# Projection operands laid out by token tile, weight parts loaded between tiles, expert results added to the residual rows in place

**Profiler page.** One profiled execution on the slowest core, in us unless ns is written; L12 is line 12 of the kernel. 1 busy time (PEld: TensorE's weight loads), 2 busy tenths in 40 slices (PEclk: granted clock), 3 DMA queues, 4 the chain that ended last, 5 costly groups with the idle time before them and its releaser, 6 DMA issues.

```text
span 706.0 us, 12494 instructions
## 1 busy us (share of the span) xinstructions
PE 659.5 (93%) x4448; PEld 444.6 (63%) x4448; DVE 396.6 (56%) x912; ACT 258.1 (37%) x484; POOL 246.2 (35%) x303
## 2 busy tenths in 40 slices
PE   3899999899999999999999989999999999999884
PEld 3777886786546666578887656555555555555431
DVE  3672699734975667637888687743232232322317
ACT  5625787632666776622112211111111111111123
POOL 5247375200935569920000122353322323132110
PEclk9999999999999999999999899999999999999997
DMA  7912211031042000063322899999999999999767
GB/s 238 253 32 66 60 33 29 1 127 31 0 182 117 1 3 1 2 239 134 135 90 92 343 378 413 418 413 413 416 417 416 416 416 419 412 418 413 292 255 297
DMA packets 50914, 155.87 MB, mean 221 GB/s; under 512 B 9508, under 2 KB 22948, under 8 KB 42672
## 3 DMA queue, kind: packets, MB, share of 16 engines
q1 hardware_dynamic: 42704, 136.32, 49.9%
q0 software_dynamic: 6432, 12.60, 4.7%
q10 hardware_dynamic: 1728, 6.29, 2.5%
HBM read 169.86 MB, written 19.92 MB: 269 GB/s over the span
## 4 chain that ended last, share of the span: by engine, by line
PE 71%; DVE 10%; DMA 6%; SPq 6%; issue 3%; ACT 2%; POOL 1%; POOLq 0%; ACTq 0%; DVEq 0%
PE bank L1069 14%; PE bank L798 10%; PE bank L976 9%; PE bank L1096 8%; PE bank L836 5%; PE bank L819 3%; DMA ring<-in_w_up 3%; SPq L489 3%; PE bank L1042 3%; PE bank L867 2%; PE bank L845 2%; SPq L497 2%; DVE tmp L1693 2%; PE bank L928 2%; PE bank L989 2%
## 5 line engine op out<-in xcount | busy, mean ns | idle before, releaser
L1069 PE MATMUL bank<-ring,tmp 128*64 128x256 f32 x896 | 99.5, 379 | 3.9 <-DMA ring<-in_w_up 3.1
L665 POOL DMA_INDIRECT expert_rows<-mix,row_now x40 | 41.0, 1026 | 161.6 <-ACT mix L1372 145.7
L1069 PEld LDWEIGHTS bank<-ring,tmp 128*64 128x64 f32 x896 | 65.5, 137 | 39.9 <-issue 9.6
L798 PE MATMUL bank<-u_high,w_high 128*128 128x256 f32 (+3 forms) x224 | 78.1, 348 | 4.9 <-DVE u_low L1630 3.1
L798 PE MATMUL bank<-u_high,w_low 128*128 128x256 f32 (+3 forms) x224 | 76.5, 342 | 0.0
L798 PE MATMUL bank<-u_low,w_high 128*128 128x256 f32 (+3 forms) x224 | 76.4, 341 | 0.0
L976 PE MATMUL bank<-ring_parts,mix_parts 128*128 128x512 f32 x240 | 64.8, 397 | 0.0
L655 POOL DMA_INDIRECT tmp<-xn_rows,idx_now x22 | 23.1, 1050 | 114.9 <-DVE idx_now L1470 97.6
L1902 DVE SCALAR_TENSOR_TENSOR rope<-rope,bank 64x256 f32<-64x256 f32 x40 | 16.6, 415 | 82.5 <-ACT rope L1365 81.5
L1365 ACT ACTIVATE rope<-bank 64x256 f32<-64x256 f32 x40 | 15.1, 378 | 129.9 <-PE bank L1069 125.5
L1372 ACT ACTIVATE mix<-bank,gate_now 128x512 f32<-128x512 f32 x40 | 27.5, 687 | 90.0 <-PE bank L1096 90.0
(11 more groups left out here) (319 smaller groups left out, 1253.7 us busy)
## 6 DMA issues: line engine op xcount, KB each, us to landing
ring<-in_w_up SPq DMA_DIRECT2D x28, 1024.0 KB
ring<-in_w_down SPq DMA_DIRECT2D x28, 1024.0 KB
ring<-in_w_gate SPq DMA_DIRECT2D x28, 1024.0 KB
mix<-in_w_gate SPq DMA_DIRECT2D x12, 1024.0 KB, 14.0
mix<-in_w_up SPq DMA_DIRECT2D x12, 1024.0 KB, 17.6
mix<-in_w_down SPq DMA_DIRECT2D x12, 1024.0 KB, 20.2
ring<-in_w_in SPq DMA_DIRECT2D x13, 512.0 KB, 4.2
ring<-expert_rows SPq DMA_DIRECT2D x12, 512.0 KB, 8.8
```

The costliest lines, as they stand in the source:

```text
L665: po.indirect_dma_start(ys_d.rearrange("r (t n) -> (r t) n", t=2), bass.IndirectOffsetOnAxis(row_now[:, 2 * j + q:2 * j + q + 1], 0), ysb[ ...
L798: last = pe.matmul(psum[u % ZB][0:m, 0:tn], w[:, t % W_RING, k, 0:m], x[:, k, t0:t0 + tn], start=(k == 0 and p == 0), stop=(k == DC - 1 an ...
L1069: last = pe.matmul(psum[q][t * WB:(t + 1) * WB, 0:F], xT[:, j, c, q * WB:(q + 1) * WB], w[:, (t * DC + c) * F:(t * DC + c + 1) * F], start ...
```

**Old kernel.**

- time, median of 3 runs: 706.21 us (705.41 to 706.7)
- span of the profiled execution: 706.0 us
- TensorE busy: 659.5 us (93%)
- VectorE busy: 396.6 us (56%)
- ScalarE busy: 258.1 us (37%)
- GpSimd busy: 246.2 us (35%)
- bytes moved by DMA: 155.87 MB
- chain that ended last: PE 71%, DVE 10%, DMA 6%, SP queue 6%

**Task.**

```python
mixed = jnp.concatenate([rmsnorm(att, att_out_norm), rmsnorm(lru, lru_out_norm)], axis=-1)
x = x + mixed @ w_out
x = x + hier_moe(rmsnorm(x, norm2), w_group, b_group, w_router, b_router, w_gate, w_up, w_down)
...
for e in range(N_EXPERTS):
    h = jax.nn.silu(t @ w_gate[e]) * (t @ w_up[e])
    out = out + gates[:, e:e + 1] * (h @ w_down[e]).astype(jnp.float32)
...
return rmsnorm(x, final_norm)
```

**Change tried.** The projection's operands are placed so that those of one token tile fill exactly one weight part of the two slots in `mix`; three of the weights' high parts go to a new buffer `w_more`, and the scratch for dynamic DMA is set to 4096. After each tile of the projection one part of slots 4 and 5 is loaded, and slot 1 is loaded whole ahead of the projection's end; before, the parts of slots 4 and 5 and two of slot 1 were loaded behind it. `expert_rows` goes: a scatter adds its rows onto `x2_rows`, and each scatter waits until the one before has landed, since a token's two rows now have the same destination. The tail reads six tiles of `x2_rows` and norms them; the loads of x2 ahead of the tail and the additions on TensorE and VectorE go. The row index of a block's second half is folded onto the 768 rows by one more VectorE operation.

```diff
         xn_d = nc.dram_tensor("xn_rows", [TOK, D], f32, kind="Internal").ap()
-        ys_d = nc.dram_tensor("expert_rows", [2 * TOK, D], f32, kind="Internal").ap()
         lead_d = nc.dram_tensor("lead_rows", [2, P], f32, kind="Internal").ap()
...
-        SPARE = LOWRANK + UPW + GG + TOK
-        W_HIGH = [(ring_parts, 0, 1), (ring_parts, D, 2), (mix_parts, SPARE, -1), (ring_parts, 3 * D, 5),
-                  (ring_parts, SLOT, 1), (ring_parts, SLOT + D, 2), (ring_parts, SLOT + 2 * D, 3), (ring_parts, 2 * D, 3)]
+        W_HIGH = [(ring_parts, 0, 1), (ring_parts, D, 2), (mix_parts, MIX_SLOTS * SLOT, -1), (ring_parts, 3 * D, 5),
+                  (w_more, 0, -1), (w_more, D, -1), (w_more, 2 * D, -1), (ring_parts, 2 * D, 3)]
         wo_high = [part[:, at:at + D] for part, at, _ in W_HIGH]
         wo_low = [ring_parts[:, 2 * SLOT + j * D:2 * SLOT + (j + 1) * D] for j in range(DC)]
-        gg_high = [part[:, at:at + TOK] for part, at in (
-            (mix_parts, SLOT), (mix_parts, SLOT + TOK), (mix_parts, LOWRANK + UPW + GG), (ring_parts, SLOT + LC * TOK))]
-        gg_low = [mix_parts[:, LOWRANK + UPW + c * TOK:LOWRANK + UPW + (c + 1) * TOK] for c in range(LC)]
-        at_low = [mix_parts[:, c * TOK:(c + 1) * TOK] for c in range(LC)]
-        at_high = mix_parts[:, LC * TOK:2 * LC * TOK].rearrange("p (c t) -> p c t", c=LC)
+        PART = DC * F
+        mixed = mix_parts[:, 0:NT * PART].rearrange("p (i k c n) -> p k c i n", i=NT, k=4, c=LC)
+        at_high, at_low, gg_high, gg_low = (mixed[:, k] for k in range(4))
         prob = softm[:, 0:2048].rearrange("p (b n) -> p b n", b=4)
...
         att_sq, att_sq1 = xb[:, 1, 0:TOK], xb[:, 2, 0:P]
+        branch = xb[:, :, 0:TOK].rearrange("p c (i n) -> p c i n", i=NT)
         xin = [tmp[:, 0:D], tmp[:, D:2 * D], tmp[:, 5 * D:6 * D], softm[:, 0:D], softm[:, D:2 * D], tmp[:, 0:D]]
...
-        fin_x = [xb[:].rearrange("p c n -> p (c n)")[:, i * D:(i + 1) * D] for i in range(3)] + \
-                [softm[:, i * D:(i + 1) * D] for i in range(2)] + [norm_row[:, 0:D]]
+        fin_x = [ring[:, i * D:(i + 1) * D] for i in range(NT)]
         fin_row = ring[:, 2 * SLOT + D:2 * SLOT + 2 * D]
-        FIN_BANKS = 4
-        fin_y = ring[:, 0:2 * NT * D].rearrange("p (k i n) -> p k i n", k=2, i=NT)
         fin_junk = ring[:, 2 * SLOT:2 * SLOT + D]
...
             load_part(0, ORDER[0], 2)
-            load_part(1, ORDER[1], 2)
-            for i in range(2, NT):
-                load_res(i)
-            sp.wait_ge(g("op"), 2 * NT)
-            for s in range(2):
-                for part in range(2):
-                    load_part(s, ORDER[s], part)
+            load_expert(1, ORDER[1])
+            for i in range(NT):
+                sp.wait_ge(g("op"), 2 * i + 2)
+                s = RING - MIX_SLOTS + i // 3
+                load_part(s, ORDER[s], i % 3)
+                if i + 2 < NT:
+                    load_res(i + 2)
+            for part in range(2):
+                load_part(0, ORDER[0], part)
...
             load_part(3, ORDER[3], 0)
-            for s in range(4, RING):
-                load_expert(s, ORDER[s])
             sp.wait_ge(g("ctl"), 1)
...
-            sp.wait_ge(g("x2st0"), 8 * NT)
-            sp.wait_ge(g("x2st1"), 8 * NT)
-            sp.wait_ge(g("x2n"), 2 * NT)
-            sp.wait_ge(g("tables"), 6)
             x2v = x2_d.rearrange("(i p) d -> i p d", p=P)
             pairs = sp.value_load(ctl[0:1, C_PAIRS:C_PAIRS + 1], min_val=NE // 2, max_val=NPC)
-            for i in range(NT):
-                if i % 2 == 1:
-                    sp.wait_ge(g("gu"), pairs * 2 + (i + 1) // 2)
-                sp.dma_start(fin_x[i], x2v[i]).then_inc(g("fx0"), 16)
...
+            sp.wait_ge(g("dn"), pairs * 2 + RING)
             sp.wait_ge(g("ys0"), pairs * 16 + 16)
             sp.wait_ge(g("ys1"), pairs * 16 + 16)
-            sp.wait_ge(g("dn"), pairs * 2 + RING)
             sp.sem_inc(g("load_go"), 1)
-            yv = ys_d.rearrange("(k i p) d -> k i p d", k=2, p=P)
             for i in range(NT):
-                for k in range(2):
-                    sp.dma_start(fin_y[:, k, i, :], yv[k, i]).then_inc(s_fy[i], 16)
+                sp.dma_start(fin_x[i], x2v[i]).then_inc(s_fy[i], 16)
...
             def split_branch(c):
-                if c == LC - 1:
-                    po.wait_ge(g("sc"), head_done(LC))
-                po.tensor_copy(gg_high[c], gg[:, c, :]).then_inc(g("ggh"), 1)
+                po.tensor_copy(gg_high[:, c], branch[:, c]).then_inc(g("ggh"), 1)
                 po.wait_ge(g("ggh"), c + 1)
-                po.tensor_tensor(gg_low[c], gg[:, c, :], gg_high[c].bitcast(f32), ALU.subtract).then_inc(g("ggl"), 1)
+                po.tensor_tensor(gg_low[:, c], branch[:, c], gg_high[:, c].bitcast(f32), ALU.subtract).then_inc(g("ggl"), 1)
             po.wait_ge(g("consts"), 16)
...
-            def spread(b, j, q):
-                po.wait_ge(g("ye"), b + 3)
+            def spread(pair, j, q):
+                po.wait_ge(g("ye"), pair * 2 + q + 3)
+                po.wait_ge(g(f"ys{1 - q}"), pair * 16 + 16 * (q + 1))
                 po.sem_inc(g("gather_go"), 1)
-                po.indirect_dma_start(ys_d.rearrange("r (t n) -> (r t) n", t=2),
+                po.indirect_dma_start(x2_d.rearrange("r (t n) -> (r t) n", t=2),
                                       bass.IndirectOffsetOnAxis(row_now[:, 2 * j + q:2 * j + q + 1], 0), ysb[:, q, :], None,
-                                      bounds_check=4 * TOK - 1, oob_is_err=False).then_inc(g(f"ys{q}"), 16)
+                                      bounds_check=2 * TOK - 1, oob_is_err=False,
+                                      compute_op=ALU.add).then_inc(g(f"ys{q}"), 16)
...
                             j = (1 - k) * LC + c
-                            high, low = (gg_high[c][:, t], gg_low[c][:, t]) if k == 0 else (at_high[:, c, t], at_low[c][:, t])
+                            high, low = (gg_high[:, c, i], gg_low[:, c, i]) if k == 0 else (at_high[:, c, i], at_low[:, c, i])
                             for p, (x, w) in enumerate(((high, wo_high[j]), (high, wo_low[j]), (low, wo_high[j]))):
...
-            pe.wait_ge(g("ctl"), 1)
-            pairs = pe.value_load(ctl[0:1, C_PAIRS:C_PAIRS + 1], min_val=NE // 2, max_val=NPC)
-            pe.wait_ge(g("hTe"), pairs * 2)
-            pe.wait_ge(g("ye"), pairs * 2 + 2)
-            pe.wait_ge(g("xT"), pairs * 2 + 2)
-            def residual(i):
-                if i >= FIN_BANKS:
-                    pe.wait_ge(g("fs"), 2 * (i - FIN_BANKS) + 2)
-                for half in range(2):
-                    pe.matmul(psum[2 * (i % FIN_BANKS) + half][:, :], ident, fin_x[i][:, half * 512:(half + 1) * 512],
-                              start=True, stop=False)
-            pe.wait_ge(g("fx0"), 16 * NT)
-            for i in range(FIN_BANKS):
-                residual(i)
-            for i in range(NT):
-                pe.wait_ge(s_fy[i], 32)
-                for half in range(2):
-                    last = pe.matmul(psum[2 * (i % FIN_BANKS) + half][:, :], ident,
-                                     fin_y[:, 0, i, half * 512:(half + 1) * 512], start=False, stop=True)
-                last.then_inc(g("fp"), 1)
-                if 1 <= i and i - 1 + FIN_BANKS < NT:
-                    residual(i - 1 + FIN_BANKS)
         @block.scalar
...
             for i in range(NT):
-                ac.wait_ge(g("fs"), 2 * i + 2)
+                ac.wait_ge(s_fy[i], 16)
                 link(ac.activation(fin_junk, fin_x[i], ACT.Square, accum_out=ssq3[:, i:i + 1]))
...
                                        op0=ALU.add, op1=ALU.add).then_inc(g("idx"), 1)
-            v.tensor_scalar(row_to[:, b0:b0 + n], psum[7][:, 0:n], 2.0, C("half2"), ALU.mult, ALU.add).then_inc(g("tables"), 1)
+            v.wait_ge(g("idx"), 2 * part + 4)
+            link(v.tensor_tensor(second[:, 0:n], second[:, 0:n], psum[7][:, 0:n], ALU.add))
+            v.tensor_scalar(row_to[:, b0:b0 + n], second[:, 0:n], 2.0, C("half2"), ALU.mult, ALU.add).then_inc(g("tables"), 1)
...
             v.wait_ge(g("frow"), 16)
-            v.wait_ge(g("fx0"), 16 * NT)
-            def add_rows(i):
-                v.wait_ge(s_fy[i], 32)
-                v.wait_ge(g("fp"), i + 1)
-                for half in range(2):
-                    cut = slice(half * 512, (half + 1) * 512)
-                    v.tensor_tensor(fin_x[i][:, cut], fin_y[:, 1, i, cut], psum[2 * (i % FIN_BANKS) + half][:, :],
-                                    ALU.add).then_inc(g("fs"), 1)
-            add_rows(0)
             for i in range(NT):
-                if i + 1 < NT:
-                    add_rows(i + 1)
                 v.wait_ge(g("fq"), i + 1)
...
     }
-    nc = bacc.Bacc("TRN2", target_bir_lowering=False, num_devices=1)
+    nc = bacc.Bacc("TRN2", target_bir_lowering=False, num_devices=1, dynamic_dma_scratch_size=4096)
     arrays, args = {}, []
```

(41 more changed lines are left out.)

**Outcome.** Slower: a run takes 7.8% more time than it did.

The changed kernel takes 761.25 us against 706.25 us, 1.0778 times as long (95% interval 1.0758 to 1.0798). The forecast was 695 us.

A forecast was written before the change was run, and what follows sets the result against it. The prediction took TensorE, never idle mid-stage while the DMA engines are full at 416 GB/s, to pace the expert stage at 12.35 us a pair. Early loads -3, tail -12, scatter chain +4 gave near 695 us, 685 to 716 in 8 of 10 cases.

The forecast's parts named there:

- About 3 us go: Near the expert stage's end: eight 1 MB parts loaded earlier cover TensorE's 3.1 us wait for weights, saving about 3 us.
- About 12 us go: In the tail: half the reads and no additions, saving 7.6 + 4.5, about 12 us of 28.5 us.
- 7.6 us for the loads: In the tail: twelve 0.5 MB loads need 15.1 us at 416 GB/s, six need 7.6 us, so 7.6 us go.
- 4.5 us for the additions: In the tail: additions estimated as a third of the other 13.4 us, so 4.5 us go.
- In turn they need at least 2 x 6.7 = 13.4 us per pair against 12.35: In the expert stage: two scatters in turn need at least 13.4 us per pair of blocks, against the pairs' 12.35 us.
- the gather in the same queue: In the scatter chain: this gather, or the read for the add, may lengthen the 13.4 us per pair; no size given.
- The buffers absorb about a pair of lag, and the latency should fall once the loads run out, so I charge 4 us: In the expert stage: buffers and later falling scatter latency limit the scatter chain's likeliest cost to 4 us.
- The other side that was named: In the expert stage: adding scatters take 8 to 9 us, pairs 17 us, TensorE waits, near 722 us; chance of slower 0.25.

**Why the prediction was wrong.**

**The main cause.** Each token has two expert rows, and the change adds both onto one row of x2, so every scatter waits until the one before has landed. While weights fill the DMA engines, an adding scatter lands 8.5 us after its issue (median, 495 to 637 us), and 0.8 us pass until the next is issued. Two of them make a pair of blocks 16.3 us long on average over the stage, where it was 12.8 us; in the stretch with the most load, from 509 to 684 us, ten pairs take 175 us, 17.5 us each, where TensorE needs 12.35 us. The chain of scatters, not TensorE, sets the end: the last landing came at 741 us instead of 676 us. Taking away both the wait and the add, with a tensor of its own for the second scatter of a pair, brought the kernel from 761.25 to 693.29 us.

**How that splits.** With plain scatters in turn the kernel took 723.24 us: the wait alone costs 30.0 us, with a landing of 6.8 us as before. With adding scatters whose pairs write two tensors, so that neither waits for the other, it took 710.14 us: the add alone costs 16.9 us, on another path. It takes more time of the DMA engines, weights come later, and TensorE waits 14.4 us for them, against 1.5 us with plain scatters; the rest of the 16.9 us is not accounted for. Together they cost 68.0 us, 21 us more than the sum, and the trace shows where the two meet: in turn the add's longer landing lies on the chain twice a pair; without the turn it is hidden. The mean step from scatter to scatter is 8.15 us with the add and 7.12 us without (277.5 us over 39 steps), which over 39 steps is 40 us; 723.24 to 761.25 is 38 us. With the two gains below the account closes: -3.5 for the loads, -9.9 for the tail and +68.0 are +54.6 us, and 55.0 us were measured.

**"About 3 us go" for the early loads: the size right, the place only in part.** With the loads and the layout alone the kernel took 703.19 us, 3.5 us under before. But TensorE's wait for weights near the end, which was to go whole, only fell from 3.1 to 1.5 us. In the two traces, 6.0 us apart, the larger part lies ahead of the pairs, which the prediction did not count: the first scatter starts at 419.2 instead of 423.7 us. No run shows why; the granted clock from 395 to 410 us differs too (1.00, before 0.89).

**"About 12 us go" in the tail: near, with the parts mis-sized.** From that kernel to the one with plain scatters without the turn is 9.9 us, and from the kernel before to the changed one the stretch from the last landing to the end fell from 30.0 to 20.6 us. The prediction added 7.6 us for the loads and 4.5 us for the additions. In the traces of the two kernels of this step the last load that counts arrives 20.9 us after the last scatter's landing (669.6 to 690.5 us) and then 11.6 us after it (670.9 to 682.4 us), 9.3 us less; what follows fell from 9.5 to 7.9 us, 1.6 us less. The additions had run beside the loads, and a saving behind a longer path does not count: in the kernel before, the chain went through TensorE's sums to 693.4 us, as its line shows, and with the loads and the layout alone through the last load.

```profile
691.62 1.73 PE bank L1132 x4
```

**"In turn they need at least 2 x 6.7 = 13.4 us per pair against 12.35": the mechanism right, the size too low.** As the bound that it was called, it held. Two terms were missing: 0.8 us from a landing to the next issue, twice a pair, and the add's longer landing. With plain scatters and the 0.8 us the sum is 2 x (6.8 + 0.8) = 15.2 us, and that kernel's pairs measured 14.7 us on average (544 to 603 us); with the add it is 2 x (8.5 + 0.8) = 18.6 us in the loaded stretch, against 17.5 us measured for the ten pairs. What the gather in the same queue adds, which the prediction also named, no run separates.

**"The buffers absorb about a pair of lag, and the latency should fall once the loads run out, so I charge 4 us": the step that failed.** The charge of 4 us measured 68.0 us. A buffer absorbs a lag once, not in every pair; the prediction's own excess, 13.4 - 12.35 = 1.05 us at the least and 4.65 us at 17 us a pair, is 15 to 65 us over the 14 pairs after 495 us. And less was there to absorb than assumed. What ScalarE waited for in the changed kernel, and what TensorE waited for (us in total, times, longest):

```profile
ACT mix L1335 <- POOL row_now L680: 126.7, 15, 17.1
...
ACT mix L1335 <- DMA x_rows<-mix,row_now: 71.4, 18, 6.7
...
PE bank L1070 <- DVE rope L1874: 34.1, 10, 7.9
```

ScalarE's copy into the scatter buffer waits for the next row indices, which GpSimd, whose instructions run in order, writes only after it has issued the second scatter of the pair before. Behind that copy stands ScalarE's next activation, behind that VectorE's product, and behind that TensorE, which waited 34.1 us there: so the scatters' delay reaches it. Nor did the loads run out: a slot is reloaded when a pair has left it, so slower pairs spread the same weights over more time, and the engines were 81 to 103% busy in each of five windows from 495 to 700 us. Only at 699 us, with the weights in, did a pair fall to 11 us. With the reloads left out the landing fell to 4.5 us and the kernel, still adding in turn, took 694.64 us. So the latency does fall with the load, as was argued, but here it stayed high for most of the stage.

**The other side that was named,** adding scatters of 8 to 9 us, a pair of 17 us, 722 us, was the right mechanism at the right size per pair. Only its sum was wrong: an excess of 17 - 12.35 = 4.65 us over the 14 pairs after 495 us is 65 us, which from 706 - 15 us gives 756 us, near the measured 761.

**The wait could not simply be dropped.** The Trainium skill, "DMA: Bandwidth & Descriptors", section "Rules for kernel authors", says that an accumulating DMA reads its destination and writes it later, that another write landing in between is lost, and that one has to wait for the earlier DMA's semaphore. No run here shows it: none tries adding scatters that overlap on the same rows.

**What to carry to other kernels.**

Putting DMAs in turn changes their price from throughput to latency: count landing plus re-issue for every link, read the landing in the stretch where the other loads run, and compare the sum with the period of the stage; any excess is paid in every round. A buffer pays for it once, and latency does not recover while the slowed stage itself paces the loads that cause it. Adding in the DMA saves reads at the end, but the engine time that it takes is on the same engines as the loads.

**What the hardware showed beyond that.**

An adding scatter takes 1.57 us on GpSimd, a plain one 0.99 us. For the same 12.6 MB the software queue had 8992 packets instead of 6432, 64 more per scatter, and its packets took 7.8% of 711.9 us = 55.5 us instead of 4.9% of 690.3 us = 33.8 us of all 16 engines (the kernels without the turn). Full engines then moved 393 instead of 416 GB/s.

A plain scatter of at most 256 KB landed in 2.1 us on quiet engines (one scatter, the last of the kernel before) and in 6.7 us on full ones.

```profile
673.93 2.10 DMA expert_rows<-mix,row_now
```

How many rows that one scatter moved is not recorded. The Trainium skill, "DMA: Bandwidth & Descriptors", section "Anatomy of one DMA — SWDGE (gpsimd) path", gives about 2.0 us plus the bytes over 436 GB/s, by which 256 KB would be 2.6 us (an estimate from that page); the trace comes near that only where the engines are quiet.

With TensorE busy for 79 of 95 us the granted clock of that stretch was 0.89, a mean of the upper level (1.00, 2.4 GHz) and the lower one (0.50, 1.2 GHz), where it was 1.00 with 95 of 95. From 530 to 535 us it was 0.50, behind 5 us with 0.45 us of TensorE work. The same 4400 matmuls were busy for 658.6 us in all, against 635.8 us with plain scatters without the turn. That is a consequence here: the chain from 509 us on holds no TensorE time.
